# A hybrid decoder block on eight cores: contiguous weight blocks, separate log and exp for q and k, a place of its own for the conv accumulator, four places for w_out's rows

### What does this kernel compute?

```python
mod = silu(c) @ w_ada + b_ada            # shift1, scale1, gate1, shift2, scale2, gate2
h = rms_norm(x, norm1_g) * (1 + scale1) + shift1
b_gate, c_gate, u, q, k, v = split(h @ w_in)
y_conv = b_gate * causal_depthwise_conv(c_gate * u, conv_w)     # 3 taps
q, k = rms_norm(q), rms_norm(k)                                 # per head
# stick-breaking attention, causal: z = q k / 8
#   a = exp(log_sigmoid(z) + sum over later keys of log(1 - sigmoid(z)));  y_attn = a v
mix = concat(rms_norm(y_conv), rms_norm(y_attn))
x = x + gate1 * (mix @ w_out)
h2 = rms_norm(x, norm2_g) * (1 + scale2) + shift2
out = x + gate2 * (relu(h2 @ w_ff1) ** 2 @ w_ff2)
```

### What was edited?

The weights are rearranged before the launch so that each block's 128 partitions are 128 contiguous rows of 4096 f32 (rows of 2 KB to 4 KB before). Of the first loads, the second `w_ada` block waits until the second x block has landed. The exp that follows the log in q's and k's norms becomes a step of its own in ScalarE's order. The conv accumulator leaves the buffer of the c gate. `w_out`'s rows are loaded into four places instead of two, two of which lie where the first MLP block goes, which now waits for the last of them. The second norm's output of tile 0 moves to where the first `w_ff2` blocks go, and those wait for its last transpose. The last two adaLN blocks swap places, three of the A products move in the filler, and constants of the planner change, so the order of all three engines is planned anew.

```diff
-ADA_MID = (6, 7, 8, 9, 4, 5, 10, 11)
+ADA_MID = (6, 7, 8, 9, 4, 5, 11, 10)
...
-    q += weave(qkv(3), conv(2)[:6], 6) + [("A", 4)] + conv(2)[6:15] + [("A", 5)] + conv(2)[15:] + [("A", 10)] + conv(3)[:CUT] + out(0)[:8] + [("A", 11)] + out(0)[8:] + conv(3)[CUT:] + norm2(0)
+    q3 = weave(qkv(3), conv(2)[:6], 6)
+    q += q3[:20] + [("A", 4)] + q3[20:] + [("A", 5)] + conv(2)[6:] + [("A", 11)] + conv(3)[:CUT] + out(0) + conv(3)[CUT:] + [("A", 10)] + norm2(0)
...
-DMA_RATE = 0.32
+DMA_RATE = 0.34
...
+QFIRST = 2.0
+ALIAS = False
...
-AGE_A, AGE_D, AGE_S = 0.0, 0.0, 4.0
-LOOK = 60
-CUT = 18
+AGE_A, AGE_D, AGE_S = 1.0, 0.0, 10.0
+LOOK = 80
+CUT = 24
...
-                op("D", b, ("A", b))
+                op("A", ("QE", t, it), ("A", b))
+                op("D", b, ("A", ("QE", t, it)))
...
+            if x[0] in ("Q", "QB", "QE"):
+                return (ready[o] - QFIRST, 4, 0)
...
-    wada_d = di("w_ada", [D, 6 * D], F32)
-    win_d = di("w_in", [D, DIN], F32)
+    wada_d = di("w_ada", [12 * 128, 4096], F32)
+    win_d = di("w_in", [6 * 128, 4096], F32)
...
-    wff1_d = di("w_ff1", [D, DFF], F32)
-    wff2_d = di("w_ff2", [DFF, D], F32)
+    wff1_d = di("w_ff1", [8 * 128, 4096], F32)
+    wff2_d = di("w_ff2", [8 * 128, 4096], F32)
...
-    acc = csb
+    acc = view(201, [128, 512], F32)
...
-    wo32 = [view(174, [128, D], F32), view(68, [128, D], F32)]
+    wo32 = [view(o, [128, D], F32) for o in (174, 68, 122, 126)]
...
-    xn2 = [view(178 if t == 0 else 170, [128, 4, D], BF16) for t in range(4)]
+    xn2 = [view(130 if t == 0 else 170, [128, 4, D], BF16) for t in range(4)]
...
         for kc in range(2, 8):
-            sp.wait_ge(v_ev, VEV[("W", kc - 2)])
-            sp.dma_start(out=wo32[kc % 2], in_=wout_d[kc * 128:(kc + 1) * 128, :]).then_inc(ld_wo[kc % 2], 16)
+            if kc < 4:
+                sp.wait_ge(p_fill, last_of(("V",), (3,)))
+            else:
+                sp.wait_ge(v_ev, VEV[("W", kc - 4)])
+            sp.dma_start(out=wo32[kc % 4], in_=wout_d[kc * 128:(kc + 1) * 128, :]).then_inc(ld_wo[kc % 4], 16)
...
-            return wada_d[:, ci * 512:(ci + 1) * 512].rearrange("(kc p) n -> p kc n", p=128)
+            return wada_d[ci * 128:(ci + 1) * 128, :]
...
-            pool.dma_start(out=ring[slot], in_=wff1_d[512 * h:512 * h + 512, q * 1024:(q + 1) * 1024].rearrange("(kc p) n -> p kc n", p=128)).then_inc(ld_ring[slot], 16)
+            pool.dma_start(out=flat(ring[slot]), in_=wff1_d[(2 * q + h) * 128:(2 * q + h + 1) * 128, :]).then_inc(ld_ring[slot], 16)
...
         for ci in ADA_HEAD:
-            pool.dma_start(out=wa_head[ci], in_=ada_src(ci)).then_inc(ld_wah[ci], 16)
+            if ci == 1:
+                pool.wait_ge(ld_xs[0][1], 16)
+            pool.dma_start(out=flat(wa_head[ci]), in_=ada_src(ci)).then_inc(ld_wah[ci], 16)
...
+        pool.wait_ge(v_ev, VEV[("W", 7)])
         pool.wait_ge(v_ev, VEV[("QB", 3, 7)])
         w1_load(0, 0, 0)
...
         w1_load(0, 1, 1)
+        pool.wait_ge(p_fill, FILL[("N", 0, 7)])
         w2_load(0, 0, 2)
         w2_load(0, 1, 3)
...
                 act.activation(out=rin[n % 2], in_=bank(BANK[task]), func=AF.Ln, bias=sm(SM_C64)).then_inc(a_ev, 1)
-                act.wait_ge(a_ev, e - 1)
+            if k == "QE":
+                n = QBS.index(("QB",) + task[1:])
+                act.wait_ge(a_ev, AEV[QBS[n]])
                 act.activation(out=rin[n % 2], in_=rin[n % 2], func=AF.Exp, scale=-0.5).then_inc(a_ev, 1)
...
-        "w_ada": f(inputs["w_ada"]),
-        "w_in": f(inputs["w_in"]),
+        "w_ada": lay(f(inputs["w_ada"]).reshape(8, 128, 12, 512).transpose(2, 1, 0, 3)),
+        "w_in": lay(f(inputs["w_in"]).reshape(8, 128, 6, 512).transpose(2, 1, 0, 3)),
```

More of the change, by code:

```diff
@@ L125, in modes @@
         return first + "v"
-    return first + ("f" if UNITS[n][2] >= 4 * UNITS[n][0] else "s")
+    return first + ("f" if UNITS[n][2] >= 4 * UNITS[n][0] and not MASK else "s")
 def took(e, t):
@@ L141, in took @@
                 s += w(n) + (SWITCH["v", "s"] if s else 0)
-                if UNITS[n][2] >= 4 * UNITS[n][0]:
+                if UNITS[n][2] >= 4 * UNITS[n][0] and not MASK:
                     s += 0.11 + SWITCH["s", "f"]
@@ L150, in took @@
             return {"AU": 0.065, "AL": 0.107, "AR": 0.05}[k] + 0.836e-3 * 2 * (512 - qlo_of(t[1]))
-        return {"X": 0.97, "XR": 0.49, "T": 0.68, "Q": 0.5, "QB": 1.3, "RS": 0.5, "NS": 0.97, "NR": 0.5, "N": 0.68, "F1": 0.5}[k]
+        return {"X": 0.97, "XR": 0.49, "T": 0.68, "Q": 0.5, "QB": 0.575, "QE": 0.535, "RS": 0.5, "NS": 0.97, "NR": 0.5, "N": 0.68, "F1": 0.5}[k]
     if k == "VA":
         return 0.058 + 1.055e-3 * 2 * (512 - qlo_of(t[1]))
+    if k == "VM":
+        return 0.26
     if k == "VY":
@@ L171 @@
 NA = 3
-ALIAS = True
+MASK = False
+LATE1 = None
+LATE2 = 0
+QFIRST = 2.0
+ALIAS = False
 def avs_of(n):
@@ L278, in plan @@
                    ("D", ("C",) + last + (2 if ALIAS else 1,)) if p == 0 and n else None, ("D", ("CT",) + last + (2,)) if p == 1 and n else None)
+                if p == 2 and LATE2 is not None:
+                    ops[("P", g + (0,))].append(("D", ("CT", t, j, LATE2)))
+                if p == 1 and n and LATE1 is not None:
+                    ops[("P", g + (0,))].append(("D", ("CT",) + last + (LATE1,)))
                 if p == 1:
@@ L290, in plan @@
                 if t == 0:
-                    op("D", ("NS", t, tbi), ("D", x), *tile_ops(2, Q), ("P", ("A", 11)))
+                    op("D", ("NS", t, tbi), ("D", x), *tile_ops(2, Q), ("P", ("C", 3, 3, 0, 1)))
                 else:
@@ L302, in plan @@
                 qq, t = FSTEPS[s]
-                op("P", x, ("M", ("w1", s if s < 4 else -1, qq)), *[("A" if on_act(("N", t, kc)) else "D", ("N", t, kc)) for kc in range(4)], ("D", ("A", 11)), ("P", f1[f1.index(x[:-1]) - 1] + (1,)) if f1.index(x[:-1]) else None)
+                op("P", x, ("M", ("w1", s if s < 4 else -1, qq)), *[("A" if on_act(("N", t, kc)) else "D", ("N", t, kc)) for kc in range(4)], ("D", ("A", 11)), ("D", ("A", 10)), ("P", f1[f1.index(x[:-1]) - 1] + (1,)) if f1.index(x[:-1]) else None)
             else:
@@ L335, in plan @@
         op("A", ("AU", n), ("P", ("PB", n)), ("D", ("VA", n - 4)) if n >= 4 else None)
-        op("A", ("AL", n), ("A", ("AU", n)), ("P", ("PA", n - 2)) if n >= 3 else None)
+        if MASK and kb >= 4 * i:
+            op("D", ("VM", n), ("A", ("AU", n)))
+        op("A", ("AL", n), ("A", ("AU", n)) if not MASK or kb < 4 * i else ("D", ("VM", n)), ("P", ("PA", n - 2)) if n >= 3 else None)
         op("A", ("AR", n), ("P", ("PA", n)), ("D", ("VA", n - 2)) if n >= 2 else None)
@@ L371, in plan @@
     for kc in range(2, 8):
-        move("S", ("wo", kc), 0.5, ("D", ("W", kc - 2)))
+        move("S", ("wo", kc), 0.5, ("D", ("W", kc - 4)) if kc >= 4 else None, *(tile_ops(3, ("V",)) if kc < 4 else []))
     move("S", ("g2b",), 0.5, ("D", ("QB", 3, 7)))
@@ L379, in plan @@
     for ci in ADA_HEAD:
-        move("G", ("ada", ci), 2.0)
+        move("G", ("ada", ci), 2.0, ("M", ("x", 0, 1)) if ci == 1 else None)
     move("G", ("win", 3, 0), 1.0)
@@ L391, in plan @@
         move("G", ("ada", a), 2.0, ("P", ("A", b)))
-    move("G", ("ada", 11), 2.0, ("P", ("A", 10)))
-    move("G", ("w1", 0, 0), 4.0, ("P", ("C", 3, 3, 2, 1)))
-    move("G", ("w2", 0, 0), 4.0)
+    move("G", ("ada", 10), 2.0, ("P", ("A", 11)))
+    move("G", ("w1", 0, 1), 2.0, ("D", ("W", 7)))
+    move("G", ("w1", 0, 0), 2.0, ("P", ("SC", 3, 3)), ("M", ("w1", 0, 1)))
+    move("G", ("w2", 0, 0), 4.0, ("P", ("N", 0, 7)))
     for f in range(1, 4):
@@ L510, in pick @@
         can = [o for s, o in cs if s <= t + 1e-6]
-        att = {"AR": 0, "AL": 1, "AU": 2, "VA": 0, "VY": 1}
+        att = {"AR": 0, "AL": 1, "AU": 2, "VA": 0, "VY": 1, "VM": 0}
         slow = ("X", "XN", "CT", "W", "NN", "NS", "VS")
@@ L612, in count @@
             continue
-        na += 2 if x[0] in ("XR", "QB", "RS", "NR") else 1
+        na += 2 if x[0] in ("XR", "RS", "NR") else 1
         aev[x] = na
@@ L740, in build @@
     ld_win3b = sem("ld_win3b")
-    ld_wo = [sem("ld_wo%d" % i) for i in range(2)]
+    ld_wo = [sem("ld_wo%d" % i) for i in range(4)]
     ld_x1 = [sem("ld_x1_%d" % i) for i in range(4)]
@@ L817, in _ @@
     def _(pool):
+        flat = lambda v: v.rearrange("p a b -> p (a b)")
         def ada_src(ci):
-            return wada_d[:, ci * 512:(ci + 1) * 512].rearrange("(kc p) n -> p kc n", p=128)
+            return wada_d[ci * 128:(ci + 1) * 128, :]
         def win_load(f):
-            pool.dma_start(out=win[f], in_=win_d[:, f * 512:(f + 1) * 512].rearrange("(kc p) n -> p kc n", p=128)).then_inc(ld_win[f], 16)
+            pool.dma_start(out=flat(win[f]), in_=win_d[f * 128:(f + 1) * 128, :]).then_inc(ld_win[f], 16)
         def w1_load(q, h, slot):
-            pool.dma_start(out=ring[slot], in_=wff1_d[512 * h:512 * h + 512, q * 1024:(q + 1) * 1024].rearrange("(kc p) n -> p kc n", p=128)).then_inc(ld_ring[slot], 16)
```

(41 more changed lines are left out.)

### Where does the old version spend its time?

The page is one execution under the profiler, slowest core; times in us unless marked ns, Lnnn a source line. Parts: engine busy times, 40 slices in busy tenths (PEclk is TensorE's granted clock), DMA queues, the critical chain, the costliest instruction groups (busy, mean ns, idle before and its releaser), DMA issues.

```text
span 1009.4 us, 18467 instructions; the slowest of 8 cores (1002.7 to 1009.4 us)
## 1 busy us (share of the span) xinstructions
PE 942.2 (93%) x5152; PEld 413.7 (41%) x5152; DVE 691.4 (68%) x1045; ACT 559.7 (55%) x763; POOL 40.3 (4%) x55
## 2 busy tenths in 40 slices
PE   1489999999999999899999998999999999999998
PEld 1234334444434433343434343444444444444443
DVE  1167858867666997977877785877646666655557
ACT  3178789999999888989888921432231111111110
POOL 5000000000000000000000000010000000000000
PEclk9999999999999999999999998999999999999999
DMA  9999203300613439605555576037044150400013
GB/s 181 158 202 179 84 1 43 44 1 2 121 27 44 93 120 167 102 1 85 84 84 84 85 189 190 39 53 115 1 74 66 29 84 8 77 1 1 21 71 159
DMA packets 42253, 80.07 MB, mean 79 GB/s; under 512 B 1712, under 2 KB 20272, under 8 KB 42160
## 3 DMA queue, kind: packets, MB, share of 16 engines
q0 software_dynamic: 34096, 50.33, 33.1%
q1 hardware_dynamic: 8064, 28.56, 8.2%
HBM read 118.73 MB, written 8.39 MB: 126 GB/s over the span
## 4 chain that ended last, share of the span: by engine, by line
PE 86%; DMA 6%; DVE 3%; issue 3%; ACT 2%; POOL 0%; DVEq 0%; ACTq 0%; POOLq 0%
PE ps L1035 22%; PE ps L1023 20%; PE ps L958 8%; PE ps L1052 5%; PE ps L928 5%; PE ps L1046 5%; PE ps L1002 4%; PE ps L1083 4%; PE ps L1066 4%; DMA arena<-w_ada 3%; PE ps L945 3%; DMA arena<-w_ff 3%; PE ps L1087 1%; DVE arena L1383 1%; ACT arena L1203 1%
## 5 line engine op out<-in xcount | busy, mean ns | idle before, releaser
L1035 PE MATMUL ps<-arena 128*128 128x512 bf16 x1024 | 231.8, 382 | 6.6 <-DMA arena<-w_ff 4.7
L1023 PE MATMUL ps<-arena 128*128 128x512 bf16 x1024 | 228.7, 379 | 0.0
L1383 DVE TENSOR_TENSOR arena<-arena 128x1024 bf16<-128x1024 f32 (+3 forms) x160 | 169.5, 1060 | 58.7 <-ACT arena L1203 55.7
L1176 ACT ACTIVATE arena<-ps 128x512 f32<-128x512 f32 x96 | 57.3, 597 | 242.2 <-PE ps L1023 239.4
L1188 ACT ACTIVATE arena<-ps 128x1024 f32<-128x1024 f32 (+3 forms) x160 | 142.7, 892 | 30.0 <-PE ps L1087 17.4
L1356 DVE TENSOR_TENSOR arena<-arena 128x512 bf16<-128x512 f32 x128 | 88.5, 692 | 96.9 <-ACT arena L1176 93.6
L1196 ACT ACTIVATE arena<-arena 128x1024 bf16<-128x1024 f32 (+3 forms) x160 | 148.3, 927 | 10.0 <-ACT arena L1188 0.4
L1203 ACT ACTIVATE arena<-ps 128x1024 f32<-128x1024 f32 (+3 forms) x160 | 141.8, 886 | 21.4 <-PE ps L1052 20.6
L1035 PEld LDWEIGHTS ps<-arena 128*128 128x128 bf16 x1024 | 98.7, 98 | 129.4 <-issue 16.2
L1023 PEld LDWEIGHTS ps<-arena 128*128 128x128 bf16 x1024 | 98.7, 98 | 117.1 <-issue 2.7
L1363 DVE TENSOR_TENSOR arena<-ps,arena 128x512 f32<-128x512 f32 x128 | 88.4, 691 | 40.5 <-PE ps L1035 39.3
(11 more groups left out here) (90 smaller groups left out, 651.3 us busy)
## 6 DMA issues: line engine op xcount, KB each, us to landing
arena<-w_ff POOLq DMA_DIRECT2D x28, 1024.0 KB, 14.9
arena<-w_ada POOLq DMA_DIRECT2D x12, 1024.0 KB, 16.0
arena<-x SPq DMA_DIRECT2D x16, 512.0 KB, 8.2
out<-arena SPq DMA_DIRECT2D x15, 512.0 KB, 2.6
arena<-x SPq DMA_DIRECT2D x3, 2048.0 KB, 19.9
arena<-w_in POOLq DMA_DIRECT2D x5, 1024.0 KB, 62.6
arena<-w_out SPq DMA_DIRECT2D x8, 512.0 KB, 6.4
arena<-x POOLq DMA_DIRECT2D x4, 512.0 KB, 55.0
```

Of the source, the lines that this page charges most:

```text
L1023: last = pe.matmul(bank(BANK[g]), lhsT=ring[base + h][:, kc % 4, ffc * 128:(ffc + 1) * 128], rhs=h2T[t][:, kc, :], start=kc == 0, stop=kc ...
L1035: last = pe.matmul(bank(BANK[g]), lhsT=gT[s % 2][:, ffc, tbi * 128:(tbi + 1) * 128], rhs=ring[base + 2 + h][:, ffc % 4, fh * 512:(fh + 1) ...
L1383: dve.tensor_tensor(out=a_v[n % NA][:, :, qlo:512], in0=u_v[n % 4][:, :, qlo:512], in1=r_v[n % 2][:, :, qlo:512], op=ALU.mult).then_inc(v_ ...
```

### How fast was the old version?

| | before |
|---|---|
| time, median of 3 | 1012.73 us (1012.42 to 1013.08) |
| the profiled execution's own time, and its span | 1011.01 us, 1009.4 us |
| spans of the 8 cores | 1002.7 to 1009.4 us |
| busy: PE, DVE, ACT, POOL | 942.2, 691.4, 559.7, 40.3 us |
| PE busy in 0 to 25, 25 to 50, 50 to 100, 100 to 150 us | 3.55, 9.80, 44.53, 46.48 us |
| PE busy in 200 to 300, 300 to 400, 600 to 700, 700 to 800 us | 98.12, 97.45, 94.20, 99.61 us |
| ACT busy in 200 to 300, 300 to 400 us | 93.07, 86.94 us |
| the longest pieces of the chain that ended last | loads of `w_ada`, 34.92 us from 4.31 us on; a load of `w_ff`, 25.63 us from 590.07 us on |
| packets of the GpSimd-issued and the SyncE-issued queue | 34096 (50.33 MB), 8064 (28.56 MB) |

### What happened to the run time?

The kernel now needs 1.0% less time.

The kernel after takes 1002.23 us (median of 4 runs, 1001.47 to 1002.87) against 1012.58 us of the kernel before beside it: ratio 0.9895, 95% interval 0.9882 to 0.9909, 10.3 us less. The forecast was 1004 us.

The account below looks back on a forecast made before the run. TensorE was taken to set the end, so only shortening its idle time counts. 1012.7 - 4 (head) - 4 (late `w_ff2` block) - 1 (new order) = 1003.7 us; predicted 1004 us, range 997 to 1010.5.

Parts of the forecast that it names:

- the late block: Start of the MLP, 611 us: longer packets give the `w_ff2` block a larger share against x, saving 4 of 4.7 us.
- the head: First loads: contiguous 8 KB runs save some 20 ns per packet on full DMA engines, shortening TensorE's waits by 4 us.
- the new order: Whole order of work planned anew: the other edits remove dependencies, not work, with ScalarE 93% busy; 1 us less.
- The way to the other side: Memory limits the head, so no gain there, and holding `w_ff2`'s first load opens 5 us waits at 450 us: 1016 us; slower 0.09.

### Why the time came out near the forecast, and where the forecast was wrong

The kernel became 10.3 us faster, 1002.2 us where 1004 us was forecast. The direction, the late block and its mechanism were right. The sum was near by luck: by the medians of the stages the head came out 5.9 us worse than forecast and the stage of attention 4.5 us better, and 2.4 us of the 10.3 us stand in no stage.

**The main cause.** Two things together. The contiguous layout removes the wait of TensorE for a block of `w_ff2` at the start of the MLP, near 611 us, and the slow clock behind it; and everything else in the change, called the new order here, shortens the attention stage. In medians over the cores, the stage after the last attention exp went from 420.4 to 416.1 us, and the stage from the head to that exp from 542.3 to 536.8 us. With the new order and the old layout these two were 424.8 and 537.7 us, so the layout is worth 8.8 us in the last stage of the new order. With the layout alone, in the old order, the last stage was 414.8 us, 5.6 us less than before: the new order takes 1.3 us of that back. Neither makes the kernel faster alone: the layout alone gave a ratio of 1.0071, the order alone 0.9992. The order alone makes the `w_ff2` block later still against its need, a wait of 4.6 to 7.5 us by core instead of 2.0 to 4.8 us. The layout alone holds up x in the head; it was tried without the wait that protects x there, and the layout with that wait in the old order was not run.

**The head, forecast 4 us less: wrong, the step that failed.** It took 20 ns of the time of each packet for a cost of the stream of weights, and longer packets to save it. With the queue of the weights alone at work, the engines wrote 158 GB/s with packets of 1 KB and 155 GB/s with packets of 8 KB; the short ones had overlapped (115.0% of the engines' time). The Trainium skill, "DMA: Bandwidth & Descriptors", Specifications, asks for 512 B or more for line rate; the rows read were 2 KB before, and the trace agrees that longer ones bring nothing. The step also read TensorE's wait of 21.3 us ahead of the first transposes as one that ends with the fourth `w_ada` block. In the trace it ended at 21.3 us, when x was normed, and the fourth block landed at 39.2 us: x has a path of its own in the head. What the forecast left out is who pays there: the queues of the engines move nearly equal numbers of packets (174 of 8 KB to 156 of x's 4 KB from 5 to 15 us, without the wait described below), so x, which the first transposes need, got 0.58 MB in 10 us instead of 1.85 MB. With the layout alone the head ended at 51.5 us instead of 43.3 us, and the first transposes waited 42.7 us on one core. The wait that holds the second `w_ada` block until the second x block has landed takes 6.0 us back (without it 51.2 us, with it 45.2 us). 1.9 us of loss remain, as the last `w_ada` block, issued only at 17.7 us, landed at 41.1 us instead of 39.2 us on one core.

**The late `w_ff2` block, forecast 4 us less: right in mechanism.** The step said that longer packets give the block a larger share against x's. They did: in 10 us beside x the blocks got 1.35 MB instead of 0.86 MB. The wait went in both orders when the layout came in. It was worth 5.6 us in the median of the cores in the old order, of which the new order left 4.3 us. The 4 us had only the wait in them and not what follows it: TensorE ran 13 matmuls in 5 us instead of 24 at a granted clock of 0.50. The wait also made the cores differ, 417.2 to 422.3 us in the last stage before and 416.0 to 416.9 us after, and the time is that of the slowest core.

**The new order, forecast 1 us less: mis-sized.** It was 4.6 us in the stage of attention (542.3 to 537.7 us with the old layout), less the 1.3 us of the last stage. It was argued that taking dependencies away removes no work, with ScalarE 93% busy. But TensorE's waits were there to be taken, and fell from 3.9 to 1.4 us between 110 and 200 us on one core. With q's and k's log and exp merged again they were 4.1 us, and the two later stages together 2.6 us longer; with the conv accumulator in the c gate's buffer again they were 4.5 us, and the stage of attention 3.3 us longer. In the whole times neither is clear of the spread between executions, and the two can't be added, as each changed the whole plan. What the planner's constants and the four places for `w_out` are worth was not tried. Another 0.9 us of that stage (537.7 to 536.8 us) came with the layout, by what is not shown.

**The way to the other side** had two parts. The first, that nothing comes from the head, came true. The second, waits of 5 us near 450 us because the first load of `w_ff2` is held until the second norm's last transpose, did not. The layout alone, without that hold, had a 5.0 us wait of the output projection for x's reload, whose slowest block landed after 20.6 us instead of 11.2 us. In the kernel after it lands in 10.6 us. That the hold is what keeps the reload clear was not tried by itself.

### What carries over to other kernels?

Before making a load's rows longer, look at what loads beside it. Here a contended stretch was shared by the number of packets, so the load with the longer packets won: that helped the late block and hurt x in the head. A small urgent load with short packets has to be ahead of such a load, not beside it. DMA engines that were already full, with overlapping packets, were not sped up by fewer, longer packets. When two changes were made together, try each alone before crediting either: here both alone gave nothing or a loss, and the layout alone lacked the wait that protects x in the head, worth 6.0 us in the kernel after.

### What did the runs show of the hardware?

- The time that packets take can add up to more than the engines have (115.0% of 16 engines at 158 GB/s written), so a packet's time is not what it costs the stream.
- Two queues with work move nearly equal numbers of packets, whatever their size: 438 to 433 at 2 KB and 4 KB written, 176 to 174 at 8 KB and 4 KB; 585 to 504 at 1 KB and 4 KB is the least even.
- The issue of a 1 MB casting load on GpSimd took 0.54 us with 128 rows, 0.75 us with 512 rows and 0.90 us with 1024 rows.
- Behind an idle time of 4.7 us TensorE ran at a granted clock of 0.50 for 5 us, 13 matmuls instead of 24.
